# Two weight loads on ScalarE's queue within the first layer's V part, and a tile-by-tile boundary between two layers

**Profile.** The page is one execution under the profiler, slowest core; times in us unless marked ns, Lnnn a source line. Parts: engine busy times, 40 slices in busy tenths (PEclk is TensorE's granted clock), DMA queues, the critical chain, the costliest instruction groups (busy, mean ns, idle before and its releaser), DMA issues. The chain is left out here.

```text
span 2235.8 us, 30856 instructions
## 1 busy us (share of the span) xinstructions
PE 2101.1 (94%) x11955; PEld 1898.7 (85%) x11955; DVE 1286.9 (58%) x2867; ACT 514.3 (23%) x1489; POOL 766.0 (34%) x712
## 2 busy tenths in 40 slices
PE   7899999799999999997998999999689999999993
PEld 5559999799999999996445547999689999999993
DVE  1636477758995555554104334667776996455457
ACT  1501111029980000000002210211116992000000
POOL 2001455543434334330013100254555644333332
PEclk9999999899999999998998989999899999999996
DMA  6150688688889999994245342098777999999995
GB/s 217 63 185 1 242 317 317 255 304 305 304 308 395 409 409 408 407 404 163 75 156 186 113 151 85 4 382 331 281 275 266 345 329 375 408 409 409 409 408 191
DMA packets 180386, 615.05 MB, mean 275 GB/s; under 512 B 19860, under 2 KB 21908, under 8 KB 179984
## 3 DMA queue, kind: packets, MB, share of 16 engines
q1 hardware_dynamic: 101392, 327.75, 38.8%
q0 software_dynamic: 78848, 285.31, 33.9%
HBM read 608.77 MB, written 4.22 MB: 274 GB/s over the span
## 5 line engine op out<-in xcount | busy, mean ns | idle before, releaser
L850 PE MATMUL bank<-x_transposed,expert_rows 128*128 128x208 f32 (+1 forms) x4096 | 714.4, 334 | 0.0
L879 PE MATMUL bank<-act,expert_rows 128*128 128x208 f32 (+1 forms) x4096 | 693.7, 333 | 3.1 <-DVE act L1578 2.8
L850 PEld LDWEIGHTS bank<-x_transposed,expert_rows 128*128 128x128 f32 x4096 | 695.8, 191 | 0.4 <-issue 0.2
L879 PEld LDWEIGHTS bank<-act,expert_rows 128*128 128x128 f32 x4096 | 692.8, 190 | 3.7 <-DVE act L1578 3.1
L1530 DVE SCALAR_TENSOR_TENSOR x_nat<-gathered_rows,gather_w,x_nat 128x1024 f32<-128x1024 f32 x256 | 328.9, 1285 | 296.6 <-DMA gathered_rows<-peer_v,gather_idx 295.6
L656 POOL DMA_INDIRECT gathered_rows<-peer_u,gather_idx x256 | 305.6, 1194 | 374.9 <-DVE u_dot_x L1522 279.7
L1522 DVE CUSTOM_DVE_ANT_0 gathered_rows<-gathered_rows,x_nat 128x1024 f32<-128x1024 f32 x256 | 326.1, 1290 | 182.9 <-DMA gathered_rows<-peer_u,gather_idx 182.6
L656 POOL DMA_INDIRECT gathered_rows<-peer_v,gather_idx x256 | 244.0, 953 | 390.2 <-DVE x_nat L1530 366.0
L641 POOL TENSOR_TENSOR hit<-hit,top_idx_f 128x1024 f32<-128x1024 f32 (+2 forms) x24 | 59.4, 2476 | 433.3 <-DVE hit L1495 433.3
L1147 ACT ACTIVATE hot_b<-hot_b,slots_t 128x128 f32<-128x128 f32 x400 | 164.8, 482 | 3.3
L1058 ACT ACTIVATE ln_std<-ln_mean_var 128x1 f32<-128x1 f32 (+2 forms) x12 | 2.4, 204 | 707.3 <-DVE ln_mean_var L1318 707.3
(11 more groups left out here) (245 smaller groups left out, 1488.0 us busy)
## 6 DMA issues: line engine op xcount, KB each, us to landing
expert_rows<-peer_u_t SPq DMA_DIRECT2D x256, 512.0 KB, 6.2
expert_rows<-peer_v SPq DMA_DIRECT2D x256, 512.0 KB, 8.4
peer_w_q<-peer_w_q SPq DMA_DIRECT2D x8, 2048.0 KB, 17.4
fox_w_in<-fox_w_in SPq DMA_DIRECT2D x6, 2048.0 KB, 8.1
rg_w_in<-rg_w_in SPq DMA_DIRECT2D x4, 2048.0 KB, 17.4
rg_w_out<-rg_w_out SPq DMA_DIRECT2D x1, 4096.0 KB, 12.8
gathered_rows<-peer_u,gather_idx POOLq DMA_INDIRECT x256, 8.0
gathered_rows<-peer_v,gather_idx POOLq DMA_INDIRECT x256, 11.2
```

Of the source, the lines that this page charges most:

```text
L850: last = pe.matmul(ps(name, 128, 0, TDS[layer]), lhsT=EXP[slot][:, c * 128:c * 128 + 128], rhs=XT[:, c, N0:N0 + TDS[layer]], start=c == 0, ...
L879: last = pe.matmul(ps(name, 128, 0, TDS[layer]), lhsT=EXP[slot][:, c * 128:c * 128 + 128], rhs=ACTS[:, b, 0:TDS[layer]], start=b == 0, sto ...
```

**Starting point.**

| what | value |
|---|---|
| median of 3 runs | 2235.1 us (2229.07 to 2237.49) |
| profiled execution, its own time | 2237.82 us |
| span in the profile | 2235.8 us |
| PE busy | 2101.1 us (94%) |
| DVE busy | 1286.9 us (58%) |
| ACT busy | 514.3 us (23%) |
| POOL busy | 766.0 us (34%) |
| DMA | 615.05 MB, mean 275 GB/s |

**Task.**

```python
def peer_ffn(x, w_q, keys1, keys2, u, v):
    ...
        sc, j = lax.top_k(cand, PEER_TOPK)               # 16 of 256 pairs, for 8 heads
        idx = jnp.take_along_axis(cand_idx, j, axis=-1)         # 128 experts a row, of 16384
        g = jax.nn.softmax(sc, axis=-1)
        act = jax.nn.gelu(jnp.einsum('thkd,td->thk', u[idx], xb).astype(jnp.float32))
        w = (g * act).astype(xb.dtype)
        return jnp.einsum('thk,thkd->td', w, v[idx])
...
    hp = layer_norm(ALPHA * hp + peer_ffn(hp, ...), ln_ffn_g[i], ln_ffn_b[i])
...
def fox_project(x, w_in, b_f):                                  # layer 1 begins with this
    z = x @ w_in                                                # q, k, v: 1024 columns each
```

**Modification.** ScalarE's list gets two waits and two DMA issues (the first two blocks of `fox_w_in`) in layer 0, after the last U block and ahead of the wait and the gelu on `DOTS`: one behind 99 used V blocks, one behind 119. `fox_w_in` begins 12 KB a partition lower. SyncE loads only the third block behind V. The transposes of tile 0 move ahead of those of V's result on TensorE; the copies of tile i-1's transposes move ahead of tile i's residual; and TensorE goes tile by tile through transposes and key products.

```diff
--- before.py
+++ after.py
@@ -104,6 +104,7 @@
 MIX_ORDER = [(0, 1, 2), (2, 0, 1)]
 
 WF_BLOCKS = [2, 3, 0, 1, 4, 5]
+WF_PLACE = 16 * 1024
 
 
 class Banks:
@@ -152,6 +153,8 @@
                 k.add(("g", layer, s), 8)
         for c in range(C):
             k.add(("v", layer, c), 8)
+        if layer == 0:
+            xt(2, 8, [0])
         for i in range(1, NT):
             for hf in range(2):
                 k.add(("y", layer, i, hf), 8)
@@ -172,9 +175,10 @@
     out(0, range(NT))
     peer(0)
 
-    xt(2, 8)
-    for hf in range(2):
-        for i in range(NT):
+    for i in range(NT):
+        if i:
+            xt(2, 8, [i])
+        for hf in range(2):
             k.add(("kn", i, hf), 8)
     k.add(("f",), 8)
     for m in range(C):
@@ -328,7 +332,7 @@
     YT = place("y_t", [128, C, TD], cell=[HOT0])
 
 
-    WF = place("fox_w_in", [128, 3, C, 512], cell=[RB0 + 4 * 3 * D])
+    WF = place("fox_w_in", [128, 3, C, 512], cell=[RB0])
     CACHE = place("cache_rows", [128, CSLOTS, 2, PAGES, D], cell=[RB0])
     b = [RA0]
     QF = place("q_t", [128, H, T], cell=b)
@@ -561,8 +565,7 @@
 
 
         computed(sp, ("v", 0, C - 1))
-        for blk in WF_BLOCKS[:3]:
-            load_wf(blk)
+        load_wf(WF_BLOCKS[2])
 
 
         for blk, name in zip(WF_BLOCKS[3:], (("kn", NT - 1, 0), ("kn", NT - 1, 1), ("qf", 3))):
@@ -893,6 +896,8 @@
             queries_and_scores(layer, "12", 8, 1, 2)
             u_part(layer)
             v_part(layer)
+            if layer == 0:
+                x_transposes(2, [0])
             for i in range(1, NT):
                 for hf in range(2):
                     for c in range(4 * hf, 4 * hf + 4):
@@ -907,10 +912,11 @@
             pe.wait_ge(wf_loaded[blk], 16)
             product((kind, i, hf), R[i], [(XT[:, c, O[i]:O[i] + R[i]], WF[:, WF_BLOCKS.index(blk) % 3, c, :]) for c in range(C)])
 
-        x_transposes(2)
-        x_transposed(2)
-        for hf in range(2):
-            for i in range(NT):
+        for i in range(NT):
+            if i:
+                x_transposes(2, [i])
+            x_transposed(2, [i])
+            for hf in range(2):
                 rows_product("kn", i, hf)
         pe.wait_ge(wff_loaded, 32)
         product(("f",), H, [(WFF[:, c, :], XT[:, c, :]) for c in range(C)])
@@ -1199,6 +1205,10 @@
                     for n in groups_at(layer, b - 1):
                         if n + HOTS < GROUPS[layer]:
                             hot_b(layer, n + HOTS)
+            if layer == 0:
+                for n, blk in enumerate(WF_BLOCKS[:2]):
+                    act.wait_ge(v_rows_used, -(-(RB0 - RA0 + (n + 1) * WF_PLACE) // (4 * TD)))
+                    act.dma_start(WF[:, n, :, :], a["fox_w_in"][0].rearrange("(c p) n -> p c n", p=128)[:, :, blk * 512:blk * 512 + 512]).then_inc(wf_loaded[blk], 16)
             act.wait_ge(rows_used, layer * 2 * SLOTS + SLOTS)
             act.activation(DOTS[:, :], DOTS[:, :], ACT.Gelu_apprx_tanh).then_inc(dots_gelu, 1)
             std(2 * layer + 1, 0)
@@ -1206,10 +1216,12 @@
                 name = ("v", layer, c)
                 out_of(name, YT[:, c, 0:TDS[layer]], ps(name, 128, 0, TDS[layer]))
             for i in range(1, NT):
+                if layer == 0:
+                    x_transposed(2, [i - 1])
                 std(2 * layer + 1, i)
 
         experts(0)
-        x_transposed(2)
+        x_transposed(2, [NT - 1])
 
 
         act.wait_ge(f_in, 1)
@@ -1627,13 +1639,16 @@
             for c in range(4):
                 name = ("v", layer, c)
                 out_of(name, YT[:, c, 0:TDS[layer]], ps(name, 128, 0, TDS[layer]))
-            residual("y", layer, range(1, NT), 2 * layer + 1)
+            for i in range(1, NT):
+                if layer == 0:
+                    x_transposed(2, [i - 1])
+                residual("y", layer, [i], 2 * layer + 1)
 
         mixer_residual(0, range(NT))
         experts(0)
-        x_transposed(2)
-        for hf in range(2):
-            for i in range(NT):
+        x_transposed(2, [NT - 1])
+        for i in range(NT):
+            for hf in range(2):
                 kn_out(i, hf)
```

**After the run.** The edit cost 8.8% of the run time.

The changed kernel takes 2434.24 us (median of 4 runs, 2431.78 to 2435.28) against 2236.3 us before: a ratio of 1.0878, 95% interval 1.086 to 1.0897, so 198 us slower. The profiled execution took 2433.98 us; its span is 2432.2 us.

The account below looks back on a forecast made before the run. Bound by the held gelu and additions: 1008 + 2 + 186 + 5 = 1201, layer norm to 1207, keys ending near 1261 instead of 1094; less about 4 for V, 163 us slower, 2398 us, range 2368 to 2445.

Parts of the forecast that it names:

- The main cause: ScalarE, first layer: two waits ahead of the gelu move it, its weights and all 128 additions behind 119 used V blocks.
- When the gelu would run: ScalarE, first layer: at 1008 us, as 119 V blocks are used about 25 us before V ends.
- How long the additions would take: VectorE, 128 gathered rows into tile 0: 1.45 us a row, 186 us, plus 5 while the last V blocks load.
- a loop: Gathers and additions, five in flight: landing plus 1.9 us, over 5; 2.42 us a row before, 1.45 without V loads.
- The V part: TensorE, first layer: about 4 us shorter without competing gathers.
- The boundary: TensorE behind tile 0's layer norm: about 4 us to first key product, 43.8 for six, some 6 for gaps and slow start.
- The clock: TensorE's key products: a longer slow start after idle time, within some 6 us that also cover gaps between tiles.
- What the change would have given: Whole kernel, gelu not held: only the boundary's gain stays, some 12 us, 2223 us; chance of faster 0.02.

**Why the prediction was right, and one of its terms too small.**

**The main cause was forecast, and the runs show it.** The change puts two waits, for 99 and for 119 used V blocks, into ScalarE's list ahead of the gelu of the dot products. The gelu has nothing to do with the V blocks, but it stands behind these waits. It ran at 1009.8 instead of 699.2 us, and the 128 additions that need it moved from beside the V part to behind it. TensorE then stood idle for 204.6 us. With the gelu moved ahead of the waits, and everything else left as in the change, the kernel took 2219.4 us instead of 2434.2; with the two waits alone put into the kernel before, no load moved, it took 2440.6 us instead of 2235.7. So the hold of the gelu costs 205 to 215 us, and the loads themselves nothing. That an engine works through its list in order is also what the Trainium skill states in "PSUM — Partial Sum Buffer", section "Engine vs sequencer instructions" ("queues are strict FIFO"). By that, ScalarE's row had to show one long idle stretch ending at the 119th block, and it does: 337.4 us.

**When the gelu would run** was forecast at 1008 us, from V's end less 9 blocks of 2.8 us. It was 1009.8.

**How long the additions would take is the term that was too small.** Forecast were 1.45 us a row and 191 us with the start; it was 1.73 us a row and 222 us, 31 us more, nearly all of the 36 us by which the forecast of 2398 us fell short of 2434.24. The forecast divided a loop (landing of a gather, then addition and reissue) by the five buffers, a form that gives the 2.42 us of before, and put 5.4 us at most for the landing, read from four gathers of another stage. Two things were missing:

- The landing was 6.0 us. The four gathers of the other stage were issued with none to three others in flight and landed in 4.06, 5.18, 5.45 and 5.44 us; of those in the moved chain nearly all had three or more in flight. That they wait behind each other fits this, but is not shown. The same loop with 6.0 us gives (6.0 + 1.9) / 5 = 1.58 us. That is what was measured when the addition was replaced by an operation of like length with one input from SBUF and one column of output: 1.58 us a row, with a landing of 6.1 us. With additions of 64 columns (0.28 us long, landing 5.8 us) the loop gives (5.8 + 0.9) / 5 = 1.34, and 1.35 was measured.
- The issue of a gather on GpSimd was stretched by the additions, from 0.94 to 1.31 us. With the 0.3 us to the next issue that is 1.61 us, and GpSimd's own list became what limits: it waited for VectorE in only 10 of 70 issues of the stretch from 1040 to 1160 us. These 10 waits (10.6 us in all) bring a row there to 1.71 us (70 rows in 120 us); the chain as a whole, with its slow start, took 1.73.

The stretch is to be seen in the timeline of the changed kernel:

```profile
1062.12 1.28 DVE L1542 SCALAR_TENSOR_TENSOR x_nat<-gathered_rows,gather_w,x_nat 128x1024 f32<-128x1024 f32 x1 [0.73 <-DMA gathered_rows<-peer_v,gather_idx]
1062.51 1.71 POOL L659 DMA_INDIRECT gathered_rows<-peer_v,gather_idx  x1 [0.30 <-issue]
1063.86 1.28 DVE L1542 SCALAR_TENSOR_TENSOR x_nat<-gathered_rows,gather_w,x_nat 128x1024 f32<-128x1024 f32 x1 [0.46 <-DMA gathered_rows<-peer_v,gather_idx]
1064.53 1.44 POOL L659 DMA_INDIRECT gathered_rows<-peer_v,gather_idx  x1 [0.30 <-issue]
```

The first addition ends at 1063.40, the issue that began beside it at 1064.22; the second at 1065.14 and 1065.97. Both issues end 0.8 us behind the addition, whenever they began. Between 1045 and 1195 us, 83 of 88 issues began while an addition ran. 78 of these ended 0.75 to 0.85 us behind it; the other five began within its first 0.1 us and took 0.94 us. In the V part of the kernel before, 120 of 121 issues between 705 and 1000 us began while no addition ran, and took 0.94 us, as the gathers were so slow that the two hardly met; the one that met an addition took 1.59 us and ended 0.81 us behind it.

The trace of before showed this cost, but in another stage, the first layer's U part, where the dot products run beside gathers. A dot product also has two inputs of 128x1024 from SBUF. 25 issues began during one, took 1.81 us in the mean, and 23 of them ended 0.75 to 0.85 us behind it. The first pair of rows below is such a case (607.63 and 608.45 us). The second pair is of the same stage: a product of `act` from SBUF with a PSUM bank, which writes 384 columns to SBUF, and an issue that began 0.23 us into it and still took 0.94.

```profile
606.40 1.23 DVE L1522 CUSTOM_DVE_ANT_0 gathered_rows<-gathered_rows,x_nat 128x1024 f32<-128x1024 f32 x1
...
607.19 1.26 POOL L656 DMA_INDIRECT gathered_rows<-peer_u,gather_idx  x1 [2.61 <-DVE u_dot_x L1522]
...
548.82 0.86 DVE L1578 TENSOR_TENSOR act<-act,bank 128x384 f32<-128x384 f32 x1
549.05 0.94 POOL L656 DMA_INDIRECT gathered_rows<-peer_u,gather_idx  x1 [0.60 <-DVE u_dot_x L1522]
```

In that stage 15 issues began at least 0.1 us into such a product and early enough that an end 0.8 us behind it would have made them longer; none was. So an operation that writes hundreds of columns to SBUF does not hold the issue when one of its inputs comes from PSUM: what the held issues have in common is the two inputs from SBUF. The Trainium skill, "SBUF — State Buffer", section "Who interferes with whom", has the rule: an instruction of VectorE with two inputs from SBUF contends with one of GpSimd that reads SBUF, and one with at most one such input, outside its two-port modes, does not. The runs agree on both sides: 1.31 us with two full inputs, 0.937 us with one. The same section reports that `tensor_tensor`, with two inputs, did not hold up a DMA issued by GpSimd; here, where the gather takes its rows from a list of indices, two-input operations do. Which step of the issue waits, the reading of the indices or another, no run here shows.

**The V part** was to become about 4 us shorter without gathers beside it. It did not, which makes 4 of the 36 us: from its first matmul to its end it took 360.3 us before (673.0 to 1033.4) and 360.3 after (674.3 to 1034.6), 2048 matmuls at one every 0.176 us in both. It was bound by TensorE, and the busy DMA engines cost it nothing.

**The boundary** was forecast to take 4 us from the layer norm to the first key product and 50 us from there; it took 5.4 and 45.4, 3 us less in all. The clock was forecast to cost more after a longer idle time. The granted clock was 0.50, the lower of its two levels (1.2 GHz), while TensorE stood idle and nearly up to the first key product; the 24 transposes ahead of that took 1.94 and 3.27 us, against 1.04 and 1.91 in the kernel with the gelu ahead of the waits, where V's matmuls had just ended and the clock was 1.00. The key products ran at 1.00, the upper level (2.4 GHz), from the first pair on: 13.90 us. The third number from the end of a row (PEclk) is the clock:

```profile
core 0: us, PE busy (x) PEld busy (x) DVE busy (x) ACT busy (x) POOL busy (x), PEclk, DMA share, GB/s
1239.00:1244.00 5.00, 4.83 (x24) 4.69 (x25) 3.31 (x8) 0.59 (x1) 0.00 (x0) 0.53 0.01 3
1244.00:1290.00 46.00, 43.76 (x117) 18.46 (x116) 15.68 (x26) 2.70 (x5) 5.40 (x14) 1.00 0.13 45
```

Before, TensorE had done short transposes between waits, the first 17 matmuls took 9.96 us, and the mean clock from 1050 to 1060 us was 0.74. So the longer idle time made the transposes slower, and the key products were not slowed at all.

**What the change would have given.** With the gelu free, it made the kernel 16 us faster (2219.4 against 2235.7, ratio 0.9925, interval 0.9895 to 0.9955); forecast were 12 us, and the keys of that kernel end 12.9 us earlier behind V's end than before. About half comes from each part: the tile-by-tile order with all weights loaded behind V took 2227.2 us, and there the first key product waited 5.5 us for its weights and then ran at a mean clock of 0.83. The last 3 us of the 16 lie in stages that the change doesn't touch, whose length varies by more than that from one execution to the next, and are not explained.

**What to carry to other kernels.**

A wait that is put into an engine's list for one purpose holds everything behind it: before adding one, look at what stands next in that list and who waits for it. Here the same two loads a few lines further down turned 198 us lost into 16 us won. And the rate of a stage under contention hides what limits it without: before carrying a loop of transfers to an idle stretch, read the landing time from transfers that have as many others in flight, and ask which operations will then run beside each other that did not before. Another stage of the same trace may show what that costs: here the dot products of the U part held the issues in the same way.

**What the runs showed of the hardware.**

- An indirect gather whose issue on GpSimd began more than 0.1 us into a VectorE operation with two 128x1024 inputs from SBUF (addition or dot product) ended its issue 0.8 us behind the operation; over all issues of the additions' stage that was 1.31 us in the mean instead of 0.94. A sum over the same row, with one input and 1.22 us long, left it at 0.937 us; so did a product of SBUF with PSUM that wrote several hundred columns to SBUF in 0.7 to 1.1 us, and an addition of 64 columns, 0.28 us long, at 0.94.
- 512 KB gathers of 128 rows alone reached 400 GB/s, 1.35 us each, with five buffers and short additions behind them; with full additions 320 GB/s in the same stretch, and with the one-input sums 348.
- A stream of 2048 matmuls, one every 0.176 us, took the same 360.3 us with the DMA engines fully busy beside it (406 GB/s) and with about half of that (206 GB/s).
- A third queue with a 2 MB load, at a time when the DMA engines were full, raised single waits for the gathers from about 1 to about 2 us, and did not delay TensorE's blocks.
